# Layer 1's queries from raw fp32 weights, in four column strips of TensorE

**Profile.** How to read it: one execution, slowest core, us unless ns; L and a number is a source line. 1 busy time by engine, 2 the same in 40 slices (tenths; PEclk the granted TensorE clock), 3 DMA queues, 4 the chain that set the end, 5 groups by cost and what they waited for, 6 DMA issues and landing times.

```text
span 558.9 us, 11879 instructions; the slowest of 8 cores (557.5 to 558.9 us)
## 1 busy us (share of the span) xinstructions
PE 532.1 (95%) x3681; PEld 474.7 (85%) x3681; DVE 427.4 (76%) x734; ACT 352.0 (63%) x630; POOL 152.2 (27%) x274
## 2 busy tenths in 40 slices
PE   3999999999999999999999999999998988999994
PEld 2899999999999999999999999999966644565652
DVE  3868745797887749999999994187676658998994
ACT  5675643553447657767767662376676579898873
POOL 3100600413300223555555540021450001423321
PEclk9999999999999999999999999999999999999998
DMA  7955632102021798454555445565669899999801
GB/s 186 309 183 154 203 125 76 63 16 77 18 117 58 222 336 301 162 186 156 186 167 174 156 138 176 171 191 189 196 182 303 254 345 308 307 335 339 268 0 32
DMA packets 30926, 102.92 MB, mean 184 GB/s; under 512 B 3814, under 2 KB 6298, under 8 KB 30864
## 3 DMA queue, kind: packets, MB, share of 16 engines
q1 hardware_dynamic: 30064, 100.84, 55.8%
q0 software_dynamic: 656, 1.29, 0.9%
q10 hardware_dynamic: 144, 0.02, 0.0%
HBM read 100.30 MB, written 1.95 MB: 183 GB/s over the span
## 4 chain that ended last, share of the span: by engine, by line
PE 85%; ACT 4%; DVE 4%; issue 3%; DMA 3%; SPq 0%; ACTq 0%; DVEq 0%
PE ps L505 35%; PE ps L1247 12%; PE ps L659 8%; PE ps L1883 6%; PE ps L1912 4%; PE ps L1416 3%; DMA w_raw<-in_w_tiles 3%; PE ps L1879 2%; PE ps L1185 2%; ACT w_hi L478 2%; DVE w_lo L487 2%; PE ps L548 2%; PE ps L700 1%; PE ps L730 1%; PE ps L677 1%
## 5 line engine op out<-in xcount | busy, mean ns | idle before, releaser
L487 DVE TENSOR_TENSOR w_lo<-w_raw,w_hi 128x1024 fp32r<-128x1024 f32 (+1 forms) x173 | 204.8, 1215 | 7.7 <-ACT w_hi L478 7.5
L478 ACT ACTIVATE w_hi<-w_raw 128x1024 fp32r<-128x1024 f32 (+1 forms) x173 | 173.5, 1036 | 14.5 <-PE ps L505 10.7
L505 PE MATMUL ps<-x_act_hi,w_hi 128*128 128x274 f32 x488 | 142.6, 292 | 0.6 <-DVE x_act_lo L1310 0.6
L505 PE MATMUL ps<-x_act_lo,w_hi 128*128 128x274 f32 x488 | 141.7, 290 | 0.0
L505 PE MATMUL ps<-x_act_hi,w_lo 128*128 128x274 f32 x488 | 141.5, 290 | 0.0
L505 PEld LDWEIGHTS ps<-x_act_hi,w_hi 128*128 128x128 f32 x488 | 92.0, 189 | 0.9 <-issue 0.8
L505 PEld LDWEIGHTS ps<-x_act_lo,w_hi 128*128 128x128 f32 x488 | 92.5, 190 | 0.1
L505 PEld LDWEIGHTS ps<-x_act_hi,w_lo 128*128 128x128 f32 x488 | 92.1, 189 | 0.0
L1247 PE MATMUL ps<-gated_hi,w_hi 128*128 128x274 f32 x176 | 51.0, 290 | 0.0
L1247 PE MATMUL ps<-gated_lo,w_hi 128*128 128x274 f32 x176 | 51.0, 290 | 0.0
L1247 PE MATMUL ps<-gated_hi,w_lo 128*128 128x274 f32 x176 | 51.0, 290 | 0.0
(11 more groups left out here) (335 smaller groups left out, 1180.8 us busy)
## 6 DMA issues: line engine op xcount, KB each, us to landing
w_raw<-in_w_tiles SPq DMA_DIRECT2D x176, 512.0 KB, 5.7
w_raw<-in_w_tiles SPq DMA_DIRECT2D x8, 384.0 KB, 3.1
x_act<-in_x_act SPq DMA_DIRECT2D x8, 137.0 KB, 4.2
x_hist<-in_x_hist SPq DMA_DIRECT2D x8, 127.0 KB, 5.8
consts<-in_consts SPq DMA_DIRECT2D x1, 731.0 KB, 9.5
sample_state<-in_state_gla SPq DMA_DIRECT2D x1, 512.0 KB, 6.7
out_gla_p<-prompt_state_new SPq DMA_DIRECT2D x1, 512.0 KB, 3.3
out_gla_s<-sample_state_new SPq DMA_DIRECT2D x1, 512.0 KB, 3.9
```

What stands on the lines that cost most here:

```text
L478: act.activation(WH[HSLOT[m]][:, 0:width(m)], WRAW[SLOT[m]][:, 0:width(m)], ACT.Copy).then_inc(w_hi, 1)
L487: v.tensor_tensor(WL[SLOT[m]][:, 0:w], WRAW[SLOT[m]][:, 0:w], f32(WH[HSLOT[m]][:, 0:w]), ALU.subtract)\
L505: mm = pe.matmul(out, w[SLOT[n] if w is WL else HSLOT[n]][:, c], x[:, k, cols], start=k == 0 and a == 0, stop=k == KT - 1 and a == 2)
```

**Timings so far.**

- time, median of 3: 561.39 us
- profiled execution, span of the slowest core: 558.9 us
- TensorE busy (matmul): 532.1 us, 95%
- TensorE busy (weight load): 474.7 us, 85%
- VectorE busy: 427.4 us, 76%
- ScalarE busy: 352.0 us, 63%
- chain that ended last, TensorE's share: 85%
- granted TensorE clock, slices of the span: 9 tenths or more, but for the last

**Reference program.**

```python
h = rmsnorm(x, norm_mix[1])                       # x: the core's tokens, D = 1024
q = (h @ w_q) * HEAD_DIM ** -0.5                  # 1024 x 1024, 16 heads of 64
s = einsum("bqngd,bknd->bngqk", q, k)             # masked outside the window
m = maximum(max(s, -1), sinks)
e = exp(s - m)
p = e / (sum(e, -1) + exp(sinks - m))
x = x + einsum("bngqk,bknd->bqngd", p, v) @ w_o
x = x + conv_ffn(rmsnorm(x, norm_ffn[1]))
```

**Patch.** The query tiles are no longer split. `XQ` holds the core's 82 tokens, already scaled by the norm's weights and by `rstd` (so it waits for them), padded with zeros to 96: three groups of 32 tokens. For each tile and group there are four fp32 matmuls, one for each strip of 32 columns of the array; strip j makes 32 tokens' queries in output columns 256 j to 256 j + 255, in partitions 32 j to 32 j + 31 of PSUM. All heads' queries end together, with the last tile. Four tiles come before the transposes of the values and of `x`, four after. Three copies, six transposes and copies into the attention's layout follow, and then the first scores.

```diff
+QCOLS = 4
+QTOK = 128 // QCOLS
+QGROUPS = 3
+NATIVE = {...} | set(range(T_AQ, T_AO))
...
 ffn0_act, ffn0_dve
-                act.activation(XCH[:, m, :], XC[:, m, :], ACT.Copy, scale=NW[:, c:c + 1]).then_inc(xch, 1)
-                v.scalar_tensor_tensor(out=XCL[:, m, :], in0=XC[:, m, :], scalar=NW[:, c:c + 1], in1=f32(XCH[:, m, :]),
-                                       op0=ALU.mult, op1=ALU.subtract).then_inc(xcl, 1)
...
 att_pe
             pe.wait_ge(late_free, L_KV)
-            rows_product(pe, T_AQ, XCH, XCL, Q_BANKS[0], 0, range(KT), xcl)
+            query_tiles(pe, 0, 4)
...
             turn_own(pe, 0)
-            query_half(pe, 0, 1)
-            pe.wait_ge(q_rows, 1)
-            turn_rows(pe, QR, 0, QT_BANKS[0], qt_full)
-            query_half(pe, 1, 3)
-            pe.wait_ge(q_cols, 1)
+            turn_own(pe, 1)
+            query_tiles(pe, 4, KT)
+            for g in range(QGROUPS):
+                turn_queries(pe, g)
+            pe.wait_ge(own_ops, 1 + QGROUPS)
+            pe.wait_ge(q_cols, QGROUPS)
+            pe.wait_ge(xt_done, 2)
             att_scores(pe, 0)
-            query_half(pe, 3, 4)
-            turn_own(pe, 1)
             att_scores(pe, 1)
-            query_half(pe, 4, 6)
             att_turn(pe, 0)
-            query_half(pe, 6, 8)
             att_turn(pe, 1)
-            pe.wait_ge(q_rows, 2)
-            turn_rows(pe, QR, 1, QT_BANKS[1], qt_full)
             att_values(pe, 0)
             att_values(pe, 1)
...
+        def query_tiles(pe, a, e):
+            for k in range(a, e):
+                n = T_AQ + k
+                wait_tile(pe, n)
+                pe.wait_ge(xq, k + 1)
+                for g in range(QGROUPS):
+                    for j in range(QCOLS):
+                        r = slice(QTOK * j, QTOK * j + QTOK)
+                        mm = pe.matmul(PS[r, Q_BANKS[g], 0:QWIDE], XQ[:, k, QTOK * g:QTOK * g + QTOK],
+                                       WRAW[SLOT[n]][:, QWIDE * j:QWIDE * j + QWIDE], start=k == 0, stop=k == KT - 1,
+                                       tile_position=(0, QTOK * j))
...
+        def turn_queries(pe, g):
+            pe.wait_ge(q_rows, g + 1)
+            for h in range(2):
+                c = 128 * h
+                mm = pe.transpose(PS[:, QT_BANKS[g], c:c + 128], QR[:, g, 128 * h:128 * h + 128], ident)
...
 att_act
             own_rows(act, 0)
+            own_rows(act, 1)
             round_to(act, T_AO + 3)
+            for g in range(QGROUPS):
+                act.wait_ge(tile_used, DN_EARLY + KT + g)
+                act.activation(QR[:, g, :], PS[:, Q_BANKS[g], 0:QWIDE], ACT.Copy).then_inc(q_rows, 1)
+            for g in range(QGROUPS):
+                own_queries(act, g, 0)
             att_exp(act, 0)
-            own_rows(act, 1)
             att_exp(act, 1)
-            round_to(act, T_AO + 4)
             att_cols(act, 0)
...
 att_dve, behind the copy of the keys from PSUM (i == 0), ahead of that of the values
+                if i == 0:
+                    v.wait_ge(rbq, 1)
+                    v.wait_ge(q_zero, 1)
+                    for k in range(KT):
+                        c = VEC["mix1"] + k
+                        v.scalar_tensor_tensor(out=XQ[:, k, 0:N1], in0=XC[:, k, :], scalar=NW[:, c:c + 1], in1=RBQ[:, :],
+                                               op0=ALU.mult, op1=ALU.mult).then_inc(xq, 1)
...
-            query_cols(v, 0)
-            rest_to(v, T_AO + 2)
+            rest_to(v, T_AO + 3)
+            for g in range(QGROUPS):
+                own_queries(v, g, 1)
             att_max(v, 0)
-            rest_to(v, T_AO + 3)
             att_max(v, 1)
+            sample_queries(v)
             att_norm(v, 0)
             att_norm(v, 1)
             rest_to(v, T_AO + 4)
-            query_cols(v, 1)
             head_lo(v, 0)
```

More of the change, by code:

```diff
@@ L95 @@
 NATIVE_K = [k for k in range(KT) if k // 2 in NATIVE_UP]
-NATIVE = {_t + _j for _t in UP1 for _j in NATIVE_UP}
+NATIVE = {_t + _j for _t in UP1 for _j in NATIVE_UP} | set(range(T_AQ, T_AO))
+QCOLS = 4
+QTOK = 128 // QCOLS
+QGROUPS = 3
+QPAD = QTOK * QGROUPS
+QWIDE = D // QCOLS
 def slot_plan(slots, skip=frozenset()):
@@ L301, in build @@
         XCL = at("x_own_lo", [128, KT, N1], y_end + nbytes([128, KT, N1]), F32R)
+        XQ = at("x_queries", [128, KT, QPAD], y_end)
+        assert nbytes([128, KT, QPAD]) <= 2 * nbytes([128, KT, N1])
         assert 2 * nbytes([128, KT, N1]) <= 2 * nbytes([128, N0 + 2]) + 4 * nbytes([128, N0])
@@ L340, in build @@
         YO = at("y_rows", [N1, D], hist_area + 4 * 4096)
-        QR = at("query_rows", [N1, D], hist_area + 4 * 4096)
+        QR = at("query_rows", [128, QGROUPS, QWIDE], hist_area + 4 * 4096)
         assert (len(WRAW), len(WH)) == (RAW_SLOTS[-1][1], HI_SLOTS[-1][1])
@@ L381, in build @@
         y_raw, y_hi, y_lo, tails = sem("y_raw"), sem("y_hi"), sem("y_lo"), sem("tails")
-        x_own, xch, xcl = sem("x_own"), sem("xch"), sem("xcl")
+        x_own, xch, xcl, xq = sem("x_own"), sem("xch"), sem("xcl"), sem("xq")
         tile_used, rows_half, q_rows, qt_full, q_cols = (sem(n) for n in ("tile_used", "rows_half", "q_rows", "qt_full", "q_cols"))
@@ L385, in build @@
                                                                            "rbq"))
-        own_keys, q_zero = sem("own_keys"), sem("q_zero")
+        own_ops, q_zero = sem("own_ops"), sem("q_zero")
         a_sc, a_max, a_exp, a_inv, a_p, a_tr, a_pt, a_o, zh, zl = (sem(n) for n in ("a_sc", "a_max", "a_exp", "a_inv", "a_p",
@@ L424, in used, with tiles_done @@
                 return late_full, L_KV + n - T_KV + 1
-            return tile_used, DN_EARLY + n - T_AQ + 1
+            return tile_used, tiles_done(n)
+        def tiles_done(n):
+            if n < T_AO - 1:
+                return DN_EARLY + n - T_AQ + 1
+            return DN_EARLY + n - T_AQ + QGROUPS
         def late_bank(u):
@@ L1357, in ffn0_dve @@
                                        op0=ALU.mult, op1=ALU.subtract).then_inc(xl, 1)
-                c = VEC["mix1"] + m
-                v.wait_ge(xch, m + 1)
-                v.scalar_tensor_tensor(out=XCL[:, m, :], in0=XC[:, m, :], scalar=NW[:, c:c + 1], in1=f32(XCH[:, m, :]),
-                                       op0=ALU.mult, op1=ALU.subtract).then_inc(xcl, 1)
                 rest_to(v, T_DN + 3 * m + 12)
@@ L1391, in build @@
         NSTEPS = len(STEPS)
-        Q_BANKS, AO_BANKS = (6, 7), (4, 5)
-        QT_BANKS, SCORE_BANKS = (0, 4), (2, 3, 2, 3, 4, 5)
+        Q_BANKS, AO_BANKS, XT_BANKS = (6, 7, 0), (4, 5), (4, 3)
+        QT_BANKS, SCORE_BANKS = (6, 7, 0), (2, 3, 2, 3, 4, 5)
         ATT_LOADS = 16 * 6
@@ L1451, in att_pe @@
             turn_own(pe, 0)
-            query_half(pe, 0, 1)
-            pe.wait_ge(q_rows, 1)
-            turn_rows(pe, QR, 0, QT_BANKS[0], qt_full)
-            query_half(pe, 1, 3)
-            pe.wait_ge(q_cols, 1)
-            pe.wait_ge(own_keys, 1)
+            turn_own(pe, 1)
+            query_tiles(pe, 4, KT)
+            for g in range(QGROUPS):
+                turn_queries(pe, g)
             pe.wait_ge(s_att, ATT_LOADS)
+            pe.wait_ge(own_ops, 1 + QGROUPS)
+            pe.wait_ge(q_cols, QGROUPS)
+            pe.wait_ge(xt_done, 2)
             att_scores(pe, 0)
-            query_half(pe, 3, 4)
-            pe.wait_ge(vt_done, 1)
-            turn_own(pe, 1)
             att_scores(pe, 1)
-            query_half(pe, 4, 6)
             att_turn(pe, 0)
-            query_half(pe, 6, 8)
             pe.wait_ge(vs_done, 1)
             att_turn(pe, 1)
-            pe.wait_ge(xt_done, 1)
-            pe.wait_ge(q_rows, 2)
-            turn_rows(pe, QR, 1, QT_BANKS[1], qt_full)
             att_values(pe, 0)
@@ L1476, in att_pe @@
             pe.wait_ge(sk_new, 1)
-            pe.wait_ge(q_cols, 2)
+            pe.wait_ge(q_cols, QGROUPS + 1)
             for n in range(2, NSTEPS):
@@ L1504, in att_pe @@
             out_half(pe, 1, 5, 8)
-        def query_half(pe, a, e):
-            rows_product(pe, T_AQ, XCH, XCL, Q_BANKS[1], 1, range(a, e))
+        def query_tiles(pe, a, e):
[9 more added lines that the diff above has]
+                                       tile_position=(0, QTOK * j))
+                    if k == KT - 1 or g == QGROUPS - 1:
+                        mm.then_inc(tile_used, 1)
+        def turn_queries(pe, g):
[3 more added lines that the diff above has]
+                mm = pe.transpose(PS[:, QT_BANKS[g], c:c + 128], QR[:, g, 128 * h:128 * h + 128], ident)
+            mm.then_inc(qt_full, 1)
         def out_half(pe, f, a, e):
@@ L1516, in turn_own @@
             for k in range(4):
-                mm = pe.transpose(PS[0:N1, AO_BANKS[f], 128 * k:128 * k + 128], XC[:, 4 * f + k, :], ident)
+                mm = pe.transpose(PS[0:N1, XT_BANKS[f], 128 * k:128 * k + 128], XC[:, 4 * f + k, :], ident)
             mm.then_inc(xt_full, 1)
@@ L1605, in att_act @@
```

(54 more changed lines are left out.)

**Effect.** New time over old: 1.0272, so slower.

The changed kernel takes 576.9 us against 561.3 us of the kernel before: 1.0272 times as long (95% interval 1.025 to 1.0293), 15.6 us more. Disturbed executions (the cores of a die at a lower clock) are left out of all comparisons; for one experiment, early tokens with extra products, this leaves two undisturbed ones.

What follows compares the result with a forecast made beforehand. From 405 us TensorE was taken to bound the kernel, with the attention's chain threaded through it. A first maximum 7.5 us late, less 0.5 us won back, gave about +7 us: 568.0 us, range 563.0 to 574.5 us.

Steps and rivals of the forecast that it cites:

- TensorE's work hardly shrinks: Query products on TensorE: 48 fp32r matmuls, 11.1 us, go; 96 fp32 products cost 10.3 us with four strips at once.
- TensorE idles 3.7 us ahead of the first query product: Attention start: the first query matmul, at 405.2 us before, now needs scaled tokens, 0.29 us after the keys' copy ends at 408.6 us.
- The first maximum, VectorE's first instruction on the first step's scores, starts at 423.0 us, 7.5 us late: First attention step: queries end near 420.8 us, then copies, transposes and scores take 2.2 us; the maximum started at 415.5 us before.
- From the first maximum to the third, that of the third step, 0.5 us is won back: Attention steps, 9.15 us before: now a chain of about 6 us plus VectorE's rounding wait, 1.05 + 1.2 us; perhaps 0.5 us gained.
- The rest is carried to the end: Attention to FFN: TensorE is busy throughout the FFN, so the remaining delay, about +7 us, reaches the end whole.
- The strongest way to the other side: FFN start: freed ScalarE and VectorE remove TensorE's idle 4 us, first steps' chain shrinks 4 us or more; 560.5 us; faster 0.12.

**Why the prediction was wrong.**

The prediction was slower by 7 us, 568 us with a range of 563.0 to 574.5 us; measured were 576.9 us, 15.6 us more than before. The direction was right, and so were the late start and the delay that reaches the end whole; the size was not. The step that failed is the sum itself: every stretch of TensorE was priced at the full clock. The sum made TensorE idle, and had no term for what idle time does to its clock; the runs put that term at 6.6 us. Without it the changed kernel takes 570.3 us, inside the range. The 2.3 us above 568 us that are left are two smaller terms: the first attention step began 1.0 us later than forecast, and the stretch from it to the third step took 1.15 us more than forecast.

**The main cause.** The change makes TensorE idle three times between 404 and 440 us. Its first query product must wait for the scaled tokens (3.85 us). No query matmuls are left to run between the scores of the first two attention steps and their transposes (2.58 us). And ScalarE's rounding of the fifth output tile, which the change put behind other work, holds VectorE back ahead of the third step, so that TensorE waits for it too (2.31 us); no query matmul had stood there before. These waits, the later first scores and the low clock that follows the idle times make the 15.6 us. With the clock held by 37 meaningless products in the idle times the kernel took 570.3 us, so 6.6 us are the clock. With the tokens ready early as well, and a factor of the queries left out for it, it took 565.5 and 566.2 us, so some 4.5 us are the wait at the start. Some 4.2 us are left, which are put down to the order of the work; that is argued and not shown. (The kernel before took 561.3 us beside the changed kernel and 561.6 us beside these runs, so the parts add up to 15.3 us.) The old kernel, made to idle ahead of its query matmuls, took 5.1 us more than it did, with the clock at half for some of its fp32r matmuls: the column strips aren't what lowers it. The Trainium skill, in "TensorE: Matmul & The Clock Gate", section "The HAM clock gate", says that the array's clock is gated by how busy it has recently been, 1.2 GHz when idle and 2.4 GHz when busy. The traces agree: 0.50 and 1.00 are the two levels they show in such stretches.

**TensorE's work hardly shrinks (11.1 us of split products against 10.3 us in four concurrent strips).** Right. At the full clock eight query tiles took two times 5.32 us, 10.6 us; one strip at a time they would have taken 41.3 us, an estimate from 0.43 us for a plain fp32 instruction of 512 columns. "TensorEngine Tiling (Array Packing)" of the Trainium skill, section "Key Properties", says that different tiles can load and multiply in parallel, and these rows agree. In the changed kernel itself the first four tiles took 8.0 us, and that is the clock.

**TensorE idles 3.7 us ahead of the first query product.** Right as idle time: 3.85 us were measured. Mis-sized as a cost: with the tokens scaled early, and no wait at the start, the kernel took 569.9 us, 7.0 us less than the changed one, because the clock at the first four tiles came with it (8.03 against 5.32 us, 2.7 us, on the slowest core).

**The first maximum, VectorE's first instruction on the first step's scores, starts at 423.0 us, 7.5 us late.** At full clock nearly right: 424.0 us with the clock held. In the changed kernel it was 426.3 us.

**From the first maximum to the third, that of the third step, 0.5 us is won back.** Wrong in sign. It took 9.15 us before, 9.8 us with the clock held, and 11.4 us in the changed kernel. The forecast added a chain of two steps of about 6 us and VectorE's wait for the fifth output tile's rounding, 1.05 + 1.2 us. The wait was sized right: with the clock held and the rounding put back where it was, the stretch took 7.6 us, 2.2 us less. The chain is the term that was too small, 7.6 us and not 6. So without the query matmuls, but with the rounding in its old place, this stretch was 1.5 us shorter than before; what made it longer is the moved rounding. In that kernel VectorE also had the third step's probabilities ready just before TensorE's scores ended, where the changed kernel's TensorE idled 2.31 us for them. What putting it back gives at the end isn't known, as the extra products of that kernel took the gain: 570.35 us against 570.3 us.

**The rest is carried to the end.** Right in form: the FFN added nothing, the delay was 16.3 us at its start and 16.4 us at the end of the span. But between the third maximum and the FFN 3.2 us more were lost, at the low clock behind the idle time that the moved rounding opened. The first output product came 1.1 us later still, behind 16 instructions of the sample and halo values that took 3.66 us (2.0 us with the clock held); and six output matmuls took 2.83 us where the clock held gave 1.59 us.

**The strongest way to the other side (freed ScalarE and VectorE speed up the FFN's start).** It didn't come: both engines had 8 to 10 us less to do in all, and waited in those very stretches. VectorE was idle for 6.05 us ahead of the fifth output tile's rest, because its rounding stood behind other work in ScalarE's program. The longer idle times of TensorE at the start of the FFN stayed as they were: 1.03, 1.25 and 1.05 us before, 0.92, 1.26 and 1.05 us after.

**What is not settled.** How the last 4.2 us divide. In the kernel with early tokens and held clock the first maximum is 4.5 us late, and the first scores need all 10.6 us of query products where they once needed a first half of 5.54 us; that the difference of 5.1 us is the cause is argued from the two traces. The old matmuls in the new order took 9.9 us more than before, but 2.4 us of that was a delay that the experiment itself brought in. The changed kernel with nothing but the fifth output tile's rounding put back wasn't tried: it would tell how much of the low clock behind the third idle time goes with it. Neither was a kernel with strips for one half of the heads at a time.

**What to carry to other kernels.**

Work that fills the gaps of a latency chain is worth more than its own time: it also keeps TensorE's clock up. Before taking it out, or making a product wait on an input that comes later, mark each new idle time of TensorE and price the matmuls behind it at half speed for some microseconds. Look at the other engines' programs too: here one rounding that was moved on ScalarE opened an idle time of 2.31 us on TensorE. A few meaningless products in the gaps are a quick test of how much of a loss is the clock; they must be counted anew once a gap gets shorter.

**What the runs showed of the hardware that was not expected.**

Idle times of 2.58 and 2.31 us, between short bursts of work, were enough to be followed by the low clock in the changed kernel: 16 instructions of the values took 3.65 us behind the first (2.02 us with the clock held), and 16 others 3.66 us behind the second (2.0 us).

The same idle time doesn't cost the same each time, not even in one execution. In the changed kernel the eight cores idled 3.85 us or 3.86 us ahead of the first query tiles, which then took 8.03 us on the slowest core and 7.0 to 7.1 us on the others, against 5.39 us at the full clock. In the old kernel made to idle, 24 fp32r matmuls behind 3.74 us of idle time took 7.07 to 7.33 us on seven cores and 5.74 us on one, where the granted clock stayed at 1.00; on five of the seven the low clock began only after the first matmul behind the gap. With the tokens scaled early, one core kept the full clock behind an idle time of 2.58 us as well (2.02 us for the 16 instructions of the values, 2.6 to 3.8 us on the others).

Four column strips of fp32 run all but fully at once, weight loads included: 96 instructions of 256 columns in 5.32 us, 0.055 us each, so four in 0.222 us. Alone, one would take 0.215 us by estimate, half of the 0.43 us that a plain fp32 instruction of 512 columns took in the FFN of the kernel before.
